# Attention task pairs: the row maxima are merged later, the heads are scaled earlier, and one more block of maxima comes ahead of the first rows

**Trace summary.** How to read it: one execution, slowest core, us unless ns; L and a number is a source line. 1 busy time by engine, 2 the same in 40 slices (tenths; PEclk the granted TensorE clock), 3 DMA queues, 4 the chain that set the end, 5 groups by cost and what they waited for, 6 DMA issues and landing times. The chain is left out here.

```text
span 3788.1 us, 45002 instructions
## 1 busy us (share of the span) xinstructions
PE 3471.8 (92%) x17200; PEld 2643.8 (70%) x17200; DVE 1640.9 (43%) x3029; ACT 1090.6 (29%) x1382; POOL 1323.2 (35%) x919
## 2 busy tenths in 40 slices
PE   5988999989877699999997988999999997989998
PEld 5864788878576578886575437888899574347887
DVE  6334343347344557473604632744355605522111
ACT  2244322233311232223102433222344202433222
POOL 2314444444552243433001643343400002653444
PEclk8999999999989899999997988999999998989999
DMA  5420344422100024442110001434344210012221
GB/s 222 188 90 12 115 171 162 155 96 100 56 1 1 1 100 167 149 167 94 48 63 24 1 1 56 155 139 178 138 174 171 79 66 23 1 56 82 101 87 64
DMA packets 54936, 355.54 MB, mean 94 GB/s; under 512 B 5888, under 2 KB 6912, under 8 KB 19456
## 3 DMA queue, kind: packets, MB, share of 16 engines
q1 hardware_dynamic: 54496, 351.35, 25.3%
q10 hardware_dynamic: 288, 2.10, 0.1%
HBM read 351.33 MB, written 2.10 MB: 93 GB/s over the span
## 5 line engine op out<-in xcount | busy, mean ns | idle before, releaser
L383 POOL TENSOR_TENSOR W_LO<-ring,W_HI 128x2048 fp32r<-128x2048 f32 (+1 forms) x177 | 729.6, 4122 | 1088.9 <-ACT W_HI L371 1088.9
L439 PE MATMUL PS<-H_HI,W_HI 128*128 128x512 f32 (+1 forms) x1888 | 712.5, 377 | 30.7 <-DVE H_LO L818 23.5
L441 PE MATMUL PS<-H_HI,W_LO 128*128 128x512 f32 (+1 forms) x1888 | 702.9, 372 | 0.0
L440 PE MATMUL PS<-H_LO,W_HI 128*128 128x512 f32 (+1 forms) x1888 | 702.4, 372 | 0.0
L371 ACT ACTIVATE W_HI<-ring 128x2048 fp32r<-128x2048 f32 (+1 forms) x214 | 366.2, 1711 | 480.7 <-PE PS L429 443.5
L439 PEld LDWEIGHTS PS<-H_HI,W_HI 128*128 128x128 f32 x1888 | 359.4, 190 | 94.8 <-issue 32.1
L441 PEld LDWEIGHTS PS<-H_HI,W_LO 128*128 128x128 f32 x1888 | 358.7, 190 | 63.1
L440 PEld LDWEIGHTS PS<-H_LO,W_HI 128*128 128x128 f32 x1888 | 359.4, 190 | 59.4 <-issue 0.2
L860 DVE SCALAR_TENSOR_TENSOR PS<-ring,SC,PS 128x256 f32<-128x256 f32 x768 | 376.2, 490 | 27.0
L427 PE MATMUL PS<-HID_HI,W_HI 128*128 128x512 f32 (+1 forms) x880 | 325.3, 370 | 4.9 <-DVE W_LO L383 4.0
L429 PE MATMUL PS<-HID_HI,W_LO 128*128 128x512 f32 (+1 forms) x880 | 323.8, 368 | 0.0
(11 more groups left out here) (317 smaller groups left out, 5458.0 us busy)
## 6 DMA issues: line engine op xcount, KB each, us to landing
ring<-w_tiles SPq DMA_DIRECT2D x273, 1024.0 KB, 4.8
ring<-d_tiles SPq DMA_DIRECT2D x80, 704.0 KB, 4.0
X<-xT SPq DMA_DIRECT2D x1, 2048.0 KB, 14.7
WORK<-rope_tables ACTq DMA_DIRECT2D x2, 1024.0 KB, 7.1
outT<-H SPq DMA_DIRECT2D x8, 256.0 KB, 2.2
CN<-consts SPq DMA_DIRECT2D x1, 1379.0 KB, 16.4
X<-ctxT SPq DMA_DIRECT2D x1, 1024.0 KB, 9.2
PR<-params SPq DMA_DIRECT2D x1, 465.5 KB, 3.4
```

The source lines that it names most:

```text
L383: eng.tensor_tensor(W_LO[:, b, 0:w], ring[:, g % SLOTS, 0:w], W_HI[:, b, 0:w].bitcast(F32), ALU.subtract).then_inc(sig("tile_split"), 1)
L439: pe.matmul(to, hi[:, cols(k, j)], x_hi(k), start=k == 0, stop=False)
L440: pe.matmul(to, hi[:, cols(k, j)], x_lo(k), start=False, stop=False)
L441: mm = pe.matmul(to, lo[:, cols(k, j)], x_hi(k), start=False, stop=k == n - 1)
```

**Timings so far.**

| | before |
|---|---|
| median of 3 runs | 3787.65 us (3787.46 to 3789.83) |
| the profiled execution, its time and span | 3789.83 us, span 3788.1 us |
| TensorE busy | 3471.8 us (92%) |
| VectorE busy | 1640.9 us (43%) |
| ScalarE busy | 1090.6 us (29%) |
| GpSimd busy | 1323.2 us (35%) |
| mean granted TensorE clock | 0.953 |

**Computes.**

```python
def moba_attention(q, k, v):                 # first layer, 8 heads of 64
    ...
    p = jax.nn.softmax(jnp.concatenate([s_sel, s_own], axis=-1), axis=-1)
    ...

def hybrid_mixer(hx, hc, w_in, w_out, sink, ..., lam, subln_g, lambda_init, rpb, rope_a, rope_c, ctx_out):
    ...
    y_a = window_gqa(qa, ka, va, ka_c, va_c, sink)
    y_b = conformer_conv(ub, conv_w, conv_b, conv_ln_g, conv_ln_b)
    y_c = diff_out(diff_attention_latent(qc, kc, vc, kc_c, vc_c, lam), subln_g, lambda_init)
    y_d = neighbourhood_attn(qd, kd, vd, kd_c, vd_c, rpb)
    yx = jnp.concatenate([y_a, y_b, y_c, y_d], axis=-1) @ w_out
    if not ctx_out:
        return yx, None
    yc_a = ctx_attn(qa_c, ka_c, va_c, sink)
    yc_c = diff_out(diff_weights(qc_c, kc_c, vc_c, lam), subln_g, lambda_init)
    yc_d = ctx_attn(qd_c, kd_c, vd_c)
    ...
```

**Modification.** Three things change in the list and in VectorE's part of it. First, the list opens with the maxima of the first task, then the first block of maxima of the second task, then the rows of the first; before, that block came ahead of the rows only where the second task had more than one block. Second, "heads" follows "totals" at once in the list; before, the outputs and the maxima or rows of that place came between. Third, the merging of the partial maxima is no longer done right after the last maxima of a task, but as the first part of its rows, just ahead of the wait for the transpose.

```diff
@@ pair_order
             at = len(tasks[0]["q_steps"])
-            order += q_items[:at + 1]
-            if len(tasks[1]["q_steps"]) > 1:
-                order[at:at] = [q_items[at + 1]]
-            at, due = len(order), 0
+            order += q_items[:at] + [q_items[at + 1], q_items[at]]
+            at, due = at + 2, 0
...
                 for q in closing.get(g, []):
-                    order.append(("totals", q, 0))
+                    order += [("totals", q, 0), ("heads", q, 0)]
...
                 while g < len(steps) and n > 0 and may_come(p):
                     order.append(q_items[at])
                     at, n, due = at + 1, n - 1, due - 1
-                for q in closing.get(g, []):
-                    order.append(("heads", q, 0))
@@ dve_pairs
                 ins.then_inc(sig("pair_maxima_read"), 1)
-                if j == len(tasks[p]["q_steps"]) - 1:
-                    row_maxima(p, n + 1)
-
-            def row_maxima(p, n):
-
+
+            def rows(p):
+                n = q_item["rows", p, 0]
                 task = tasks[p]
                 nq, part = task["tiles"], PARTIAL[:, p % 4, :, :, :]
-                dve.wait_ge(sig("pair_maxima_read"), b_r + n)
+                if n:
+                    dve.wait_ge(sig("pair_maxima_read"), b_r + n)
                 for u, unit in enumerate(task["units"]):
...
                 ins.then_inc(sig("pair_maxima_ready"), 1)
-
-            def rows(p):
-                n = q_item["rows", p, 0]
-                nq = tasks[p]["tiles"]
                 dve.wait_ge(sig("pair_maxima_scored"), b_q + n + 1)
```

**After the run.** New time over old: 1.0072, so slower.

The changed kernel took 3818.74 us (median, 3814.05 to 3822.76) against 3788.74 us before in the same comparison. These medians are of four runs each. The ratio goes by all 15 runs of the changed kernel (median 3816.08 us) and is 1.0072, with a 95% interval of 1.0058 to 1.0086, so the kernel is slower by about 27 us. The profiled execution took 3823.19 us, with a span of 3821.2 us.

A forecast was written before the change was run, and what follows sets the result against it. TensorE was taken to set the pace in the attention stretches, and VectorE's maxima-to-transpose chain where a task opens. Heads -2 us, openings +4 us, merges behind heads some us either way: 3790 us, range 3779 to 3802.

The forecast's parts named there:

- the later merge: Attention stretches, merging maxima with the rows: mostly nothing; where heads fall between, the transpose waits, some us either way.
- VectorE now stands at the heads until ScalarE is done: At the early heads: VectorE waits with maxima it could have read behind them; a cost given no size of its own.
- heads fill idle time of VectorE: At task closings: heads fit into VectorE's idle time and come about 2 us sooner.
- The 2 us that this was to gain: TensorE's waits for heads, 1.6 us by weight loads and 0.6 us by products, largely the same: gain some 2 us.
- The opening of the list: At three stretch openings, the first task's merge follows the second's first maxima: 1.29 us each, about 4 us in all.
- The way to a gain, 3777 us: At 28 closings, filling VectorE's idle time might take 0.4 us each off the path: about 3777 us; no chance given.

**Why the prediction was wrong.**

**The main cause.** The kernel became slower by about 27 us (ratio 1.0072, 1.0058 to 1.0086; medians 3818.74 against 3788.74 us), because two of the three moves meet at six places of the third layer, where a task ends and the rows of a later task are due. Scaling the heads right behind the totals makes VectorE stand until ScalarE has inverted the sums. Merging the maxima as part of the rows puts the merge behind those heads. TensorE needs the merge for its next transpose, so it stands too: 14.4 us in six waits. TensorE's granted clock is then lower than before in five of the six steps that follow (a step runs from one such transpose to the next), and the same products take 8.2 us more in these five. That is 22.6 of the 24.8 us by which the attention stretch of the third layer grew (216.3 to 241.1 us); the rest is a balance of gains and losses in other steps. With the heads put back at these places (seven, six of them with such a wait) and the other 21 heads left early, the stretch took 220.4 us and the kernel 1.0010 times the time before (1.0000 to 1.0020).

**The step that failed: the later merge was sized as almost nothing.** The prediction said that rows follow the last maxima at once, and that where heads fall between, the transpose waits for them; in its sum it gave that only "some us either way". It also said that VectorE now stands at the heads until ScalarE is done, but it did not put the two together, count the places, or follow the price through ScalarE. At six of 28 tasks the heads come right ahead of the rows in VectorE's order. There the chain is scores, ScalarE's exponentials, totals, logarithm, exponential, heads, merge, transpose, and the six waits of TensorE came to 14.4 us where the sum added nothing. Five of the six steps that end in these transposes grew by 1.0 to 3.2 us (the other one, which had run at a clock of 0.50 before, kept its length). Neither move does it alone. With only the heads moved the stretch took 217.6 us, with only the merge and the opening changed 219.1 us, and with all three 241.1 us.

**The step that was missing: the clock.** Nothing in the sum allowed for TensorE working more slowly after a wait. A step of 19 us behind a new wait ran at a granted clock of 0.91 instead of 1.00 and cost 1.47 us more of TensorE time for the same products. With useless products put into the six waits the same step kept 1.00, the stretch became 13.2 us shorter than in the changed kernel, and the kernel's ratio fell from 1.0072 to 1.0028, although the merge came no sooner. The Trainium skill's page "TensorE: Matmul & The Clock Gate", section "What's actually happening", says that a gate sets the array's clock by how busy it has recently been; these two runs agree with it, 0.91 with the wait idle and 1.00 with it filled. Not every slower step belongs to the waits. One near the end of the stretch was busy 4.6 us more at 0.73 instead of 1.00, and without the six waits it took as long: 18.7 us with the heads alone moved, 19.3 us with all heads put back and 18.7 us with them put back at these places only, against 14.7 us before.

**What held, and the smaller misses.** That heads fill idle time of VectorE was right where maxima come next: in the trace after, heads began 0.67 us after the start of the exponential that inverts the sums, and nobody waited for them any more. The 2 us that this was to gain did not appear; with the heads alone moved the kernel took 1.0021 times the time before (1.0011 to 1.0031). The opening of the list was put at 1.29 us for each of three stretches, about 4 us. The first transpose came 0.7, 1.4 and 0.15 us later after the start of its stretch in the first, third and fourth layers, 2.2 us in all. With the heads back at their old place and the late merge and the new opening kept, the kernel took 0.9998 times the time before (0.9988 to 1.0008). The way to a gain, 3777 us, lay outside the prediction's own range of 3779 to 3802 us; it did not come, as the transposes waited for the old merge 36.4 us, against 35.3 us before.

**Why the wait and not the work.** With VectorE only waiting for the inverted sums at the early place, and multiplying at the old one, 19.7 of the 24.8 us came back in the stretch, and the time was 1.0049 times that before (1.0032 to 1.0065). The remaining 5 us of the stretch go with the multiplication ahead of the merge, by the difference of two single traces.

**What stays open.** Early heads alone cost 0.1 to 0.3% by the times, some 4 to 12 us. The trace of that run shows only 1.4 us more in the third layer's stretch and 0.7 us in the fourth's, but it was the fastest execution of its kernel. Where the rest lies is not settled. Nor is the 0.73 of the step near the end. Each kernel has one trace, and TensorE's clock differs between them in other places as well: for the same products of the fourth layer's stretch TensorE was busy 148.8 us at 0.96 in one trace and 155.6 us at 0.92 in another.

**What to carry to other kernels.**

An engine that works through a list in order passes its own waits on to everything behind. Before moving an item that waits for a second engine, look for what a third engine needs from the items that now come after it, and count those places in the order of the list. Two moves that cost little or nothing alone can meet in one place, so price them together there. A wait of TensorE costs more than its length if the clock falls behind it: read the granted clock of the next step, not only the idle time. A step at a lower clock is not yet a consequence of the change, though: look whether it is there in a run that leaves the wait out.

**What the runs showed of the hardware.**

Waits of TensorE of only 1.8 to 3.2 us were followed by a lower granted clock at five of six places. At three of them the mean of the next step was 0.90 to 0.91 where it had been 0.97 to 1.00, so part of it ran at 1.2 instead of 2.4 GHz; at one place it stayed at 1.00. The length of a wait does not tell it by itself: in the kernel before, three waits of 2.48 us were followed by steps at 0.50, 0.53 and 1.00. Adding 14.5 us of useless products in front of the six waits made the stretch 13.2 us shorter, and left 191.9 us of useful TensorE time in it (206.4 - 14.5), less than the 196.1 us of the kernel before, whose stretch also ran partly at the lower clock (0.89 on average against 0.92 with the filling).
